# Ordering the steps of attention by a list scheduler that runs when the kernel is built

### Which function is being tuned?

```python
D_MODEL, BATCH, SEQ = 1024, 16, 2048
def reference(x, ...):
    h = rms_norm(x, norm_mix_pre_g[l])
    proj = h @ w_in[l]                       # 1024 -> 5120
    mq, mk, mv, dq, dk, dv, ga, gb = jnp.split(proj, split_at, axis=-1)
    ya = moba_attention(moba_heads(mq), moba_heads(mk), moba_heads(mv), moba_slopes)
    ...   # 8 heads of 64; gate = q . mean of each block's k; top 3 past blocks; causal, ALiBi
    yb = diff_attention(dq[:, :, 0], dq[:, :, 1], dk[:, :, 0], dk[:, :, 1], dv, lam, diff_slopes)
    ...   # a = softmax(q1 k1) - lam * softmax(q2 k2), causal, ALiBi; 4 heads, v of width 128
    yb = rms_norm(yb, diff_subln_g[l], SUBLN_EPS) * (1.0 - lam_init)
    merged = (jax.nn.sigmoid(ga) * (ya @ w_branch_a[l]) + jax.nn.sigmoid(gb) * (yb @ w_branch_b[l]))
    x = x + rms_norm(merged @ w_out[l], norm_mix_post_g[l])
    h = rms_norm(x, norm_ffn_pre_g[l])
    f = (jax.nn.silu(h @ w_gate[l]) * (h @ w_up[l])) @ w_down[l]
    return x + rms_norm(f, norm_ffn_post_g[l])
```

### What was edited?

`sequence_order` and `number_passes` give way to one scheduler. `first_stage`, the prologue, is placed as it was. From there on `schedule` keeps a model of when TensorE, ScalarE, VectorE and the three banks come free. It keeps the units in one queue and the fill steps in five (proj, guard, gate, mt, yt), each in its old order; a fill step may stand up to 5 units ahead of its planned place, or behind it. At each turn it takes, of the queue heads that the model says can start within 0.03 us, the one most behind its plan, or else the one that can start first. The model also gives each pass its bank. The programs of the engines are unchanged but for walking this order.

```diff
@@ -190,33 +190,23 @@
 AHEAD = 2
 
 
-def sequence_order():
-
-    out = first_stage()
-    out += [("qk", u) for u in range(AHEAD)]
+def attention_order():
+    out = [("qk", u) for u in range(AHEAD)]
     due = []
-    for g in range(8):
-        fill = stage_plan(g + 1)
-        for i in range(72):
-            u = 72 * g + i
-            if u + AHEAD < NU:
-                out.append(("qk", u + AHEAD))
-            out.append(("pv", u))
-            out += [(kind, ch) for at, kind, ch in due if at <= u]
-            due = [d for d in due if d[0] > u]
-            if UNITS[u].last:
-                ch = UNITS[u].ch
-                due.append((u + 1, "fin", ch))
-                if g >= 4 and UNITS[u].mp == 1:
-                    due += [(u + 2, "fb", ch), (u + 4, "fc", ch)]
-                due.sort(key=lambda d: d[0])
-            while fill and fill[0][0] < i + 1:
-                out.append(("fill", fill.pop(0)[1]))
-        assert not fill
+    for u in range(NU):
+        if u + AHEAD < NU:
+            out.append(("qk", u + AHEAD))
+        out.append(("pv", u))
+        out += [(kind, ch) for at, kind, ch in due if at <= u]
+        due = [d for d in due if d[0] > u]
+        if UNITS[u].last:
+            ch = UNITS[u].ch
+            due.append((u + 1, "fin", ch))
+            if ch // 16 >= 4 and UNITS[u].mp == 1:
+                due += [(u + 2, "fb", ch), (u + 4, "fc", ch)]
+            due.sort(key=lambda d: d[0])
     return out + [(kind, ch) for _, kind, ch in due]
-
-
-ORDER = sequence_order()
 
 
 def pass_key(st):
@@ -230,41 +220,166 @@
         self.eng, self.bank, self.prev, self.number = eng, bank, prev, 0
 
 
-def number_passes():
-
...
+def columns(n):
+    return 0.006 + 0.000415 * n
+class Model:
+    SEM, TO_PSUM = 0.10, 0.27
+    def __init__(self):
+        self.order, self.table, self.count = [], {}, {"act": 0, "dve": 0}
+        self.pe, self.busy = 0.0, {"act": 0.0, "dve": 0.0}
+        self.done = {}
+        self.free, self.holder = {5: 0.0, 6: 0.0, 7: 0.0}, {5: None, 6: None, 7: None}
+    def needs(self, kind, what):
         if kind == "qk":
+            u = UNITS[what]
+            out = [("exp", what - 3)] if what >= 3 else []
+            return out + ([("rows", u.g, u.mp, u.c // 4)] if u.c in (0, 4) and u.n == 0 else [])
+        if kind == "pv":
+            u = UNITS[what]
+            out = [("exp", what)] + ([("fin", u.ch - 2)] if u.first and u.ch >= 2 else [])
+            return out + ([("v", u.g, 3, 0, 0)] if what % 72 == 0 else [])
+        if kind != "fill":
+            return []
+        pk, g, a, b, pc = what
+        if pk in ("q", "k", "v"):
+            return [("qk" if pk != "v" else "pv", 72 * (g - 1) - 1)] if g >= 2 and b == 0 else []
+        if pk == "gi":
+            return [("ks", g, 0, 0, 0), ("q", g, b, 0, 0)]
+        if pk == "gm":
+            return [("gi", g, a, b, 0)]
+        if pk == "gr":
+            out = [("q", g, b // 4, 0, 0), ("k", g, b // 4, 0, 0)]
+            return out + ([("gm", g, a, 2, 0), ("gm", g, a, 3, 0)] if g < 4 and b >= 8 else [])
+        if pk == "mt":
+            return [("nm", g, a, b, 0)]
+        if pk == "yt":
+            return [("fin" if g < 4 else "fc", 16 * g + 9 + 2 * a)]
+        return []
+    def opens(self, kind, what):
+        return kind == "fill" and what[0] in PASS_PARTS and (PASS_PARTS[what[0]] == 1 or what[3] == 0)
+    def start(self, kind, what):
+        t = self.pe
+        for key in self.needs(kind, what):
+            if key not in self.done:
+                return None
+            t = max(t, self.done[key])
+        return max(t, min(self.free.values())) if self.opens(kind, what) else t
+    def after(self, eng, t, dur):
+        self.busy[eng] = max(self.busy[eng], t) + dur
+        return self.busy[eng] + self.SEM
+    def place(self, kind, what):
+        self.order.append((kind, what))
+        done = self.done
+        t = self.start(kind, what)
+        if kind == "qk":
+            u = UNITS[what]
+            self.pe = t + sum(columns(nq) + (columns(128) if u.last else 0) for _, _, nq in u.parts)
+            done["qk", what] = self.pe
+            done["exp", what] = self.after("act", max(self.pe + self.TO_PSUM, done.get(("pv", what - NPB), 0.0)),
+                                           0.2 + 0.00078 * u.width)
         elif kind == "pv":
+            u = UNITS[what]
+            tiles = sum(2 - q0 // 128 for _, q0, _ in u.parts)
+            self.pe = t + tiles * columns(65 if u.g < 4 else 129)
+            done["pv", what] = self.pe
+        elif kind == "fin":
+            dur = 0.54 if what < 64 else 0.6 if what % 16 < 8 else 1.05
+            done["fin", what] = self.after("dve", done["pv", CHUNK_END[what] - 1] + self.TO_PSUM, dur)
+        elif kind == "fb":
+            done["fb", what] = self.after("act", done["fin", what], 1.57)
+        elif kind == "fc":
+            done["fc", what] = self.after("dve", done["fb", what], 0.69)
         elif kind == "nt":
+            self.pe += 0.5
+        elif kind == "fill" and what[0] == "nm":
+            done[what] = self.after("dve", 0.0, 0.7)
+        elif kind == "fill":
+            pk, g, a, b, pc = what
             key = pass_key(what)
-    return table, count
-
-
-PASS, NPASS = number_passes()
+            eng = "dve" if pk in EMPTIED_BY_DVE else "act"
+            if self.opens(kind, what):
+                bank = min(self.free, key=lambda i: self.free[i])
+                self.table[key] = Pass(eng, bank, self.holder[bank])
+                self.holder[bank] = key
+                self.free[bank] = 1e9
+            n = self.table[key]
+            width = min(512, 128 * (b + 1) - 512 * pc) if pk == "gr" else 512
+            diagonal = columns(128) if pk == "gr" and pc == b // 4 else 0
+            self.pe = t + {"q": 2 * columns(512), "k": 2 * columns(512), "v": 4 * columns(128), "ks": 0.7,
+                           "gi": columns(512), "gm": 2 * columns(256), "gr": columns(width) + diagonal,
+                           "mt": columns(128), "yt": 4 * columns(128)}[pk]
+            if PASS_PARTS[pk] == 1 or b == PASS_PARTS[pk] - 1:
+                self.count[eng] += 1
+                n.number = self.count[eng]
+                dur = {"q": 1.19, "k": 1.19, "v": 0.6, "mt": 0.27, "yt": 0.6, "gr": 0.155 + 0.00105 * width,
+                       "ks": 0.3}.get(pk, 0.69)
+                done[key] = self.free[n.bank] = self.after(eng, self.pe + self.TO_PSUM, dur)
+                if pk == "ks":
+                    done[key] = self.after(eng, 0.0, 0.55)
+                if pk == "mt":
+                    done["rows", g, a, b] = done[key] + 3.6
+EARLY = 5
+def schedule():
+    m = Model()
+    for kind, what in first_stage():
+        m.place(kind, what)
+    queues = {}
+    for s in range(1, 9):
+        for at, st in stage_plan(s):
+            name = {"q": "proj", "k": "proj", "v": "proj", "gr": "guard", "nm": "guard", "ks": "gate", "gi": "gate",
+                    "gm": "gate"}.get(st[0], st[0])
+            queues.setdefault(name, []).append((72 * (s - 1) + at, ("fill", st)))
+    main = attention_order()
+    i = 0
+    while True:
+        while main and main[0][0] in ("fin", "fb", "fc"):
+            m.place(*main.pop(0))
+        if not main and not any(queues.values()):
+            break
+        found = []
+        for name, queue in queues.items():
+            while queue and queue[0][1][1][0] == "nm" and queue[0][0] <= i + EARLY:
+                m.place(*queue.pop(0)[1])
+            if queue and queue[0][0] <= i + EARLY:
+                t = m.start(*queue[0][1])
+                if t is not None:
+                    found.append((t, queue[0][0] - i, name))
+        t = m.start(*main[0]) if main else None
+        if t is not None:
+            found.append((t, 0.0, "main"))
+        now = [f for f in found if f[0] <= m.pe + 0.03]
+        name = min(now, key=lambda f: f[1])[2] if now else min(found)[2]
+        if name == "main":
+            kind, what = main.pop(0)
+            if kind == "pv":
+                i += 1
+            m.place(kind, what)
+        else:
+            m.place(*queues[name].pop(0)[1])
+    return m
+MODEL = schedule()
+ORDER, PASS, NPASS = MODEL.order, MODEL.table, MODEL.count
 
 
 def ffn_order(half):
```

More of the change, by code:

```diff
@@ L230, in __init__ @@
         self.eng, self.bank, self.prev, self.number = eng, bank, prev, 0
-def number_passes():
[L235 to L239, removed]
-        if kind == "qk":
-            pe += 0.22
-            busy["act"] = max(busy["act"], pe + 0.1) + 0.6
-        elif kind == "pv":
-            pe += 0.2
-        elif kind == "nt":
[L246 to L249, removed]
-            key = pass_key(what)
[L251 to L263, removed]
-    return table, count
```

### Where does the old version spend its time?

The page is one execution under the profiler, slowest core; times in us unless marked ns, Lnnn a source line. Parts: engine busy times, 40 slices in busy tenths (PEclk is TensorE's granted clock), DMA queues, the critical chain, the costliest instruction groups (busy, mean ns, idle before and its releaser), DMA issues.

```text
span 2928.3 us, 58171 instructions; the slowest of 8 cores (2896.2 to 2928.3 us)
## 1 busy us (share of the span) xinstructions
PE 2674.1 (91%) x19130; PEld 1529.8 (52%) x19360; DVE 1524.7 (52%) x3002; ACT 1440.1 (49%) x2910; POOL 190.6 (7%) x230
## 2 busy tenths in 40 slices
PE   4799899888899999999989889989988999999998
PEld 2465566666544444444445666666664444444444
DVE  4676777677533743233226776777783347112212
ACT  5455677677622755135224566777775237111111
POOL 0000000100011011001000000001000100210100
PEclk8878999999899999999996998999999999999999
DMA  7110111301153599456411110113023428773632
GB/s 156 12 12 21 16 17 17 38 6 17 30 62 33 177 190 151 98 105 108 87 60 12 31 17 5 14 16 38 6 31 55 44 57 235 109 108 103 84 46 94
DMA packets 229000, 184.08 MB, mean 63 GB/s; under 512 B 107818, under 2 KB 198444, under 8 KB 228716
## 3 DMA queue, kind: packets, MB, share of 16 engines
q0 software_dynamic: 199712, 87.05, 24.6%
q1 hardware_dynamic: 29004, 93.29, 10.1%
HBM read 233.52 MB, written 33.55 MB: 91 GB/s over the span
## 4 chain that ended last, share of the span: by engine, by line
PE 75%; DVE 10%; issue 7%; ACT 4%; DMA 3%; DVEq 0%; SPq 0%; ACTq 0%
PE ps L764 20%; PE ps L777 10%; PE ps L680 8%; PE ps L709 8%; PE ps L642 7%; PE ps L593 6%; DVE pmax L1057 5%; PE ps L617 5%; PE ps L726 4%; PE ps L649 3%; DMA qk<-mrow 1%; DMA xin<-x 1%; ACT pbf L836 1%; DVE tst L925 1%; PE ps L596 1%
## 5 line engine op out<-in xcount | busy, mean ns | idle before, releaser
L1057 DVE TENSOR_REDUCE pmax<-ps 128x1 f32<-128x512 f32 (+3 forms) x1280 | 756.5, 608 | 321.8 <-PE ps L680 206.6
L836 ACT ACTIVATE pbf<-ps 128x512 bf16<-128x512 f32 (+1 forms) x1152 | 643.4, 573 | 355.2 <-PE ps L593 239.0
L764 PE MATMUL ps<-reg,wgu 128*128 128x512 bf16 x2756 | 608.5, 379 | 3.2
L680 PE MATMUL ps<-qk,qk 80*128 80x512 bf16 (+3 forms) x1280 | 467.5, 368 | 66.2 <-DVE pmax L1057 33.3
L593 PE MATMUL ps<-qk,qk 82*128 82x256 bf16 (+1 forms) x2304 | 472.8, 282 | 9.1 <-DMA qk<-mrow 8.8
L764 PEld LDWEIGHTS ps<-reg,wgu 128*128 128x128 bf16 x2816 | 274.5, 98 | 326.6
L617 PE MATMUL ps<-vv,pbf 128*128 128x65 bf16 (+1 forms) x4352 | 398.5, 213 | 26.6 <-ACT pbf L836 17.5
L617 PEld LDWEIGHTS ps<-vv,pbf 128*128 128x128 bf16 x4352 | 318.4, 102 | 73.8 <-issue 39.4
L1117 DVE TENSOR_TENSOR actT<-ps,sg 128x512 bf16<-128x512 f32 x176 | 121.7, 691 | 402.8 <-PE ps L764 388.4
L642 PE MATMUL ps<-reg,wsl 128*128 128x512 bf16 x928 | 289.3, 399 | 34.0 <-DVE pmax L1057 14.4
L777 PE MATMUL ps<-Wd,actT 128*128 128x512 bf16 x1380 | 303.1, 379 | 6.1 <-DVE actT L1117 4.6
(11 more groups left out here) (103 smaller groups left out, 2438.2 us busy)
## 6 DMA issues: line engine op xcount, KB each, us to landing
xin<-x SPq DMA_DIRECT2D x58, 512.0 KB, 4.6
wgu<-w_gate POOLq DMA_DIRECT2D x44, 512.0 KB, 7.1
wgu<-w_up POOLq DMA_DIRECT2D x44, 512.0 KB, 8.9
x1s<-tst SPq DMA_DIRECT2D x32, 512.0 KB, 3.2
xin<-x1s SPq DMA_DIRECT2D x32, 512.0 KB, 4.2
y<-tst SPq DMA_DIRECT2D x32, 512.0 KB, 2.9
wsl<-w_in POOLq DMA_DIRECT2D x48, 256.0 KB, 6.6
Wd<-w_down POOLq DMA_DIRECT2D x22, 512.0 KB, 10.8
```

The costliest lines, as they stand in the source:

```text
L680: ins = e.matmul(ps[:, bank, 0:k1 - 512 * pc], lhsT=q[0:80, b * 128:(b + 1) * 128], rhs=kx[0:80, 512 * pc:k1], start=True, stop=not diagonal)
L764: ins = e.matmul(ps[:, b0 + up, :], lhsT=wg[:, kc, w0:w0 + 128], rhs=h2T[:, kc, cs], start=(kc == 0), stop=(kc == 7))
L836: e.activation(out=PBF[us % NPB][:, 0:w], in_=ps[:, us % 3, 0:w], func=AF.Exp).then_inc(s_exp, 1)
L1057: e.tensor_reduce(out=pmax[a][:, b, pc:pc + 1], in_=ps[:, bank, 0:nk], axis=AX.X, op=ALU.max).then_inc(s_edve, 1)
```

### How long did it take before?

| what | value |
|---|---|
| time, median of 3 runs | 2938.29 us (2923.99 to 3283.14) |
| profiled execution | 2929.88 us; span 2928.3 us on its slowest core |
| spans of the 8 cores | 2896.2 to 2928.3 us |
| TensorE busy | 2674.1 us, 91% |
| VectorE busy | 1524.7 us, 52% |
| ScalarE busy | 1440.1 us, 49% |
| chain that ended last | TensorE 75%, VectorE 10%, issue 7%, ScalarE 4%, DMA 3% |

### What was predicted before the run?

The prediction took TensorE to bound attention, with no engine full. Per sequence, 31 us of idle time and about 9 us of maximum rows, less 6 us for new waits, gave 34 us: 2938 - 68 = 2870 us, range 2805 to 2925 us.

### Faster or slower?

The kernel now needs 3.2% less time.

| what | before | after |
|---|---|---|
| time, median | 2936.96 us | 2837.03 us (2835.11 to 2840.32) |
| profiled execution, and its span | 2929.88, 2928.3 us | 2835.11, 2833.6 us |
| spans of the 8 cores | 2896.2 to 2928.3 us | 2820.7 to 2833.6 us |
| TensorE, share of the span | 91% | 93% |

The ratio of the times is 0.9675, with a 95% interval of 0.9642 to 0.9709: 3.25% faster. Executions in which one die (cores 0 to 3 or 4 to 7) was disturbed are left out of every ratio, while a median can hold them, and from the profile of the kernel with no step ahead of its plan only cores 0 to 3 are used for that reason.

A forecast was written before the change was run, and what follows sets the result against it.

The forecast's parts named there:

- the place: Attention alone changes, bounded by TensorE, whose idle time comes from its own order; prologue, merge and feed-forward part stay.
- steps moved forward: In attention, passes up to five units early let maximum rows leave nearly 6 us sooner, worth about 9 us a sequence.
- which waits would shrink: In attention, half of 62.4 us of TensorE idle time, waiting for PSUM banks, probabilities and maximum rows, goes: 31 us.
- four lines of TensorE: Guard passes, projections, weighted sums and scores in attention, said to idle 62.4 us between 100 and 830 us.
- two wrong steps of 40 us: In attention, 31 us from idle time of four TensorE lines and about 9 us from the maximum rows' chain part.
- new waits: 6 us a sequence taken off the gain, since VectorE and ScalarE follow the same order and durations are fixed guesses.
- The fear that fixed durations would miss: In attention, misassigned banks and early passes filling VectorE's and ScalarE's queues could give 3032 us; over 2% slower: 0.08.

### Why was the prediction right, and where its steps failed?

The forecast was 2870 us, in a range of 2805 to 2925 us, with an even chance of over 2% faster; measured were 2837.0 us, 3.25% faster (ratio 0.9675, 0.9642 to 0.9709).

**The main cause.** TensorE stops less in front of fill steps that can't start yet, because the scheduler lets units and other fill steps go ahead until the blocked step has both its PSUM bank and its inputs. In the second group of attention, at full clock in both kernels, this is 83.4 against 74.7 us, and in it the chain's issue and VectorE's maxima fall from 17.9 to 3.4 us. With a choice that is blind to banks the kernel kept 1.0% of the 3.25%, blind to inputs 0.5%; with the fill steps in one queue, where none may pass another, 1.2%; with the old order and only the new banks two executions took 2907.0 and 2901.2 us, about 0.8% less.

These ratios mix the order with TensorE's clock, which changed from kernel to kernel. The table takes them apart: attention's time a sequence (mean of both sequences over 8 cores, 4 in the third row), the part of it at the lower clock level, an estimate of the time at full clock (0.35 us taken off for each us at the lower level, from the groups read under "the clock" below), and what issue and the maxima hold in the chain. All in us.

| kernel | attention | at the lower level | estimate at full clock | issue and maxima |
|---|---|---|---|---|
| before | 652.1 | 81.7 | 624 | 136 |
| after | 609.3 | 49.3 | 592 | 65 |
| no step ahead of its plan | 608.6 | 50.8 | 591 | 70 |
| old order, new banks | 640.7 | 64.5 | 618 | 139 |
| choice blind to banks | 637.1 | 37.4 | 624 | 142 |
| choice blind to inputs | 640.4 | 76.8 | 614 | 75 |
| one queue of fill steps | 633.2 | 52.5 | 615 | 93 |
| old order, 2 units later in four groups | 649.7 | 58.5 | 629 | 158 |

With 0.3 or 0.4 in place of 0.35 no row moves against the first by more than 2.2 us. So the order is worth about 32 us a sequence at full clock. Blind to banks it is worth nothing: by this estimate that kernel's 1.0% is the clock's. Blind to inputs the waits for banks are gone (75 us), but 10 us of the 32 is all that is kept, as TensorE's idle time before scores without maximum rows grew from 3.5 to 16.6 us.

**Right: the place.** That attention alone changes, that TensorE's own order makes its idle time, and that VectorE's and ScalarE's work stays: attention lost 86 of the 86 us of the mean span. Within it the prediction made no difference between groups, and the first four gave 41 of the 43 us a sequence.

**Wrong: steps moved forward.** The prediction let part of the gain come from steps that stand up to five units early, so that maximum rows leave nearly 6 us sooner, worth 9 us a sequence. Most steps came later instead, transposes of maxima by 2.9 units in the first four groups, and with none allowed ahead of its plan the kernel still had a ratio of 0.9709. TensorE's idle time on the maximum rows grew, from 3.5 to 9.4 us a sequence, and their part of the chain from 12.3 to 16.2 us (means of 8 cores and both sequences). Later by a fixed amount is no substitute: two units in the first four groups gave a ratio of 1.0012.

**Wrong: which waits would shrink.** The prediction took half, 31 us a sequence, off the idle time of four lines of TensorE. In the first sequence of the slowest cores those four lost 9 us, from 58.8 to 50.2. All of TensorE's idle time fell by 22 us, from 75.6 to 53.1, 14 us of it in front of passes that were in no term of the sum. The chain's issue fell from 74 to 40 us and the maxima from 54 to 25 us; the prediction quoted both, and took nothing for them beyond that idle time.

**Left out: the clock.** In the clock records of attention the lower of the two levels (1.2 for 2.4 GHz) held 81.7 us a sequence before and 49.3 us after, means of 8 cores and both sequences. The prediction put this at nothing, though one of its two stretches showed a clock of 0.90. What a microsecond of it costs was read inside the kernel before, where the same group ran with and without it: 90.4 us with 23.9 us at the lower level, 83.4 us without, so 0.3 us; a line through 16 values of the first group gives 0.38. That makes about 11 us (32 x 0.35) of the 43 us a sequence, an estimate; the sum of the groups, each taken to full clock by a line of its own, fell from 624 to 593 us, which leaves 31 us to the order and 12 to the clock. The Trainium skill (TensorE: Matmul & The Clock Gate, Terms) takes the penalty as about the time at the reduced rate times one minus the rate, which gives an estimate of 0.5 us for each us at half clock; here 0.3 to 0.4 was measured. That TensorE waits in part of that time anyway may be why; no run shows it. The cores also grew more alike: in attention of both sequences they had 137 to 182 us at the lower level before, 92 to 102 us after. The slowest core before had 14 us more than the mean, about 5 us of time by the 0.35, so the clock gives about half of the 9 us that came from the narrower spread of the cores (32 to 13 us).

**The size.** 34 us a sequence were forecast, 43 measured on the mean of the cores: two wrong steps of 40 us, less 6 for new waits, stood for a gain of 31 from the order and 12 from the clock. That the total lay in the range is luck in good part: waits that it counted shrank less, others that it did not count shrank more, and the clock came on top. The fear that fixed durations would miss did not come true as a whole, but two groups became slower, the sixth from 88.4 to 91.4 us and the last from 64.6 to 67.3 us. In both TensorE waits longer for maximum rows (1.3 to 5.1 us and 2.0 to 4.3 us) and has more of the lower clock (3.8 to 10.0 us and 13.6 to 17.5 us), which together is more than the loss.

**Still open.** What starts a stretch at the lower clock. With the banks alone changed it nearly left the second and third groups (18.8 and 16.6 us to 1.3 and 3.4) and grew in the first (26.9 to 36.9), so it changes when nothing but the banks does; no run here set it by itself. The gain of the banks alone has no interval either, and the new order with the old rule for banks was not tried.

### What carries over to other kernels?

In an order that is fixed when the kernel is built, give each step the place at which all that it needs is ready by a model of measured durations, banks and inputs together, and let steps of different kinds pass each other. Seeing banks alone brought about 10 us a sequence at full clock and seeing inputs alone nothing, where both brought 32. The Trainium skill (Perfetto Trace Analysis, Matmuls) has independent matmul groups rotate through PSUM banks so that the emptying of one overlaps the matmuls of the next; here three banks rotated before and after, and what counted was the step that asked for the next one: with new banks in the old order the second group took 81.8 us, with the new order 74.7. Count the idle time of all lines of the engine, not of the four costliest, which showed 9 of 50 us here where all showed 22. Compare one repeated stretch at one clock before a gain is put down to the order: the kernel whose choice is blind to banks was 1.0% faster, by this estimate all of it the clock's.

### What did the hardware show that was not expected?

A group with the same work differs by 7 us between two sequences of one core, by its clock alone (90.4 and 83.4 us), and the time at the lower level follows changes that move no work.

The longest piece of the chain in attention of the slowest core is as long after as before (11.03 and 10.88 us), and stands in the sixth group of both: two small transfers of maximum rows, here issued at 506.75 us, while the transfers of the merge weights fill the DMA engines. How often TensorE waits for these rows does depend on the order. GpSimd issues the merge weights from 0.8 to 0.9 us after the group's start on, in both kernels; the row transfers went out at 4.7 us and now go out at 8.2 to 8.5 us, and TensorE waits for them in all 16 sequences (1.4 to 7.8 us) where it waited in 6 of 16. With no step allowed ahead of its plan they go out at 7.2 to 7.8 us, and it waits in 2 of the 8 sequences of cores 0 to 3. Why so small a shift decides it is open. The DMA view of the kernel after, 494 to 520 us, and SyncE's and GpSimd's issues in it:

```profile
q0 software_dynamic: 8951, 2.25, 98.2%
q1 hardware_dynamic: 150, 0.28, 3.4%
```

```profile
506.75 2.90 SPq L1319 DMA_DIRECT2D qk<-mrow  x2
...
496.52 2.63 POOL L1254 DMA_DIRECT2D wsl<-w_in  x3 [79.60 <-PE ps L764]
499.12 0.79 POOL L1259 DMA_DIRECT2D wm<-w_branch_a  x1
```

8951 packets of about 250 bytes (2.25 MB) took 98% of the 16 engines' time, and the rows issued among them land 11 us after their issue, on the path of the scores. Moving those loads was not tried.
